# Normed activations staged in two small buffers, and rebuilt for the T tiles on GpSimd

## The edit

The normed input goes into two buffers of 704 columns (`u_tmp`, in rows 20 and 24 of `arena`), used in turn, instead of `ybuf`; from the third pair of tiles on VectorE waits until the low half of the pair before the last is made. In each layer's FFN GpSimd now adds the high and the low half of `u`, tile by tile, into rows 11 to 18 of `arena`, in the order 0, 4, 1, 5, ..., ahead of its sums of weight blocks. A T job waits for the two rows that it reads. The first T job moves from the 10th unit of the wave to the 11th, the other three from the 11th and 12th unit of the wave and the first plain unit to the gate unit of group 0, the gate unit of group 2 and the up unit of group 0 of the plain tile. The counts of `block_made` shift by the eight additions of each layer.

```diff
--- before.py
+++ after.py
@@ -166,6 +166,7 @@
             return arena[:, row, 0:2 * GW].rearrange("p (a t) -> p a t", a=2)
 
         h_tmp, part_h = pair(19), third(19, 2)
+        u_tmp = [pair(20), pair(24)]
         sq_y, sum_y = [third(23, 0), third(23, 1)], third(23, 2)
         rs_y, rs_t, rs = ([third(row, j) for row in (25, 24)] for j in range(3))
 
@@ -482,7 +483,7 @@
                 when = at[p - 1, "M6"] if p else start - 5
                 for name in ("A11", "A12", "A22"):
                     add_block(p, name, when, load, behind if name == "A22" else early)
-                base = place["pair"] * 4
+                base = place["pair"] * 4 + 8 * (layer + 1)
                 place["pair"] += 1
                 pool_jobs[layer].append((load, first, base))
                 when = at[p - 1, "M4"] if p else start - 2
@@ -561,8 +562,8 @@
             WAVE[b] = []
             for j in range(12):
                 WAVE[b].append(add_ffn_unit(wave[j % 4], j // 4))
-                if j > 8:
-                    add_t_job(WAVE[b][j], layer, j - 9)
+                if j == 10:
+                    add_t_job(WAVE[b][j], layer, 0)
             for half_ in range(2):
                 r0 = half_ * KF * P
 
@@ -571,8 +572,8 @@
                         v = add_ffn_visit(layer, half_, i, kind, home=home)
                         for g in range(3):
                             n = add_ffn_unit(v, g)
-                            if half_ == 0 and (kind, g) == ("gate", 0):
-                                add_t_job(n, layer, 3)
+                            if half_ == 0 and (kind, g) in (("gate", 0), ("gate", 2), ("up", 0)):
+                                add_t_job(n, layer, (("gate", 0), ("gate", 2), ("up", 0)).index((kind, g)) + 1)
                             if half_:
                                 guard[n] = guard["next"]
                 if half_ == 0:
@@ -835,8 +836,7 @@
             yield
             for j in range(4):
                 act.wait_ge(t_ready, KD + 4 * gg + j + 1)
-                act.activation(u[:, 0, 2 * j:2 * j + 2, cols(g)], ybuf[:, 2 * j:2 * j + 2, cols(g)],
-                               ACT.Copy).then_inc(u_hi, 1)
+                act.activation(u[:, 0, 2 * j:2 * j + 2, cols(g)], u_tmp[j % 2], ACT.Copy).then_inc(u_hi, 1)
                 yield
 
         def dve_chain(dve, chain, b, g):
@@ -851,8 +851,8 @@
 
             def low(j):
                 dve.wait_ge(u_hi, KD + 4 * gg + j + 1)
-                dve.tensor_tensor(u[:, 1, 2 * j:2 * j + 2, cols(g)], ybuf[:, 2 * j:2 * j + 2, cols(g)],
-                                  u[:, 0, 2 * j:2 * j + 2, cols(g)], ALU.subtract).then_inc(u_lo["dve"], 1)
+                dve.tensor_tensor(u[:, 1, 2 * j:2 * j + 2, cols(g)], u_tmp[j % 2], u[:, 0, 2 * j:2 * j + 2, cols(g)],
+                                  ALU.subtract).then_inc(u_lo["dve"], 1)
             root(0)
             yield
             if b == 0 and g == 0:
@@ -874,9 +874,11 @@
             root(1)
             yield
             for j in range(4):
+                if j > 1:
+                    dve.wait_ge(u_lo["dve"], KD - len(POOL_LO) + 4 * gg + j - 1)
                 for k in (2 * j, 2 * j + 1):
                     col = GN(*NORMS[b][1]) + k
-                    ins = dve.scalar_tensor_tensor(ybuf[:, k, cols(g)], hT[:, k, cols(g)], gains[:, col:col + 1],
+                    ins = dve.scalar_tensor_tensor(u_tmp[j % 2][:, k % 2, :], hT[:, k, cols(g)], gains[:, col:col + 1],
                                                    rs[1], ALU.mult, ALU.mult)
                 ins.then_inc(t_ready, 1)
                 if j:
@@ -1214,6 +1216,7 @@
             ahead, t13, t24 = two(11 + k + KD // 2), two(19), two(20)
             if k:
                 dve.wait_ge(hid_ready, t_free[n])
+            dve.wait_ge(block_made, 8 * layer + 2 * k + 2 + (len(pool_jobs[0]) * 4 if layer else 0))
             dve.tensor_tensor(t13, far, near, ALU.subtract).then_inc(evac["dve"], 1)
             dve.wait_ge(evac["dve"], t_turn[n])
             dve_links["t"].link(dve.tensor_tensor(t24[:, 0], ahead[:, 1], t13[:, 0], ALU.subtract))
@@ -1230,6 +1233,12 @@
 
         def pool_ffn(pool, layer):
 
+            gg = 3 * (2 * layer) + 2
+            done = 8 * layer + (len(pool_jobs[0]) * 4 if layer else 0)
+            u_made(pool, gg, KD - 1)
+            for j in range(KD):
+                k = j // 2 + j % 2 * (KD // 2)
+                pool.tensor_tensor(arena[:, 11 + k, :], u[:, 0, k, :], u[:, 1, k, :], ALU.add).then_inc(block_made, 1)
             for load, first, base in pool_jobs[layer]:
                 raw = raw_blocks[LOADS[load].raw == "both"]
                 a11, a12, a21, a22 = (raw[:, 4 * k:4 * k + 4, m, :] for k, m in ((0, 0), (1, 0), (0, 1), (1, 1)))
```

## The program it belongs to

```python
h = h + rmsnorm(mix, g[1])
h = h + rmsnorm(swiglu(rmsnorm(h, g[2]), w_gu[layer], w_down[layer]), g[3])

def swiglu(x, w_gu, w_down):
    gate, up = jnp.split(x @ w_gu, 2, axis=-1)
    return (jax.nn.silu(gate) * up) @ w_down
```

## The kernel as it stood

| what | value |
|---|---|
| median of 3 runs | 2788.1 us (2786.06 to 2790.42) |
| the profiled execution's own time | 2788.1 us |
| its span | 2786.5 us |
| TensorE matmul busy | 2671.2 us (96%) |
| VectorE busy | 1259.3 us (45%) |
| ScalarE busy | 1027.8 us (37%) |
| GpSimd busy | 441.9 us (16%) |
| TensorE's share of the chain that ended last | 88% |

### Its profile

How to read it: one execution, slowest core, us unless ns; L and a number is a source line. 1 busy time by engine, 2 the same in 40 slices (tenths; PEclk the granted TensorE clock), 3 DMA queues, 4 the chain that set the end, 5 groups by cost and what they waited for, 6 DMA issues and landing times.

```text
span 2786.5 us, 49505 instructions
## 1 busy us (share of the span) xinstructions
PE 2671.2 (96%) x20201; PEld 1898.5 (68%) x20201; DVE 1259.3 (45%) x2099; ACT 1027.8 (37%) x1889; POOL 441.9 (16%) x491
## 2 busy tenths in 40 slices
PE   7999898989999999999999999999989999999997
PEld 5666565655688668875567666666646886788764
DVE  5555542425854214445753434344468441154444
ACT  4454332324444213434433232323355342243332
POOL 3000013222032002212200101010101220122121
PEclk9999999999999999999999999999999999999998
DMA  7211269671211311134433322222411122111442
GB/s 242 61 39 41 72 217 318 227 261 59 73 62 31 90 40 62 61 120 125 103 75 55 70 56 71 57 67 61 154 57 65 48 59 66 37 62 47 146 120 83
DMA packets 256236, 261.76 MB, mean 94 GB/s; under 512 B 10420, under 2 KB 217562, under 8 KB 255372
## 3 DMA queue, kind: packets, MB, share of 16 engines
q1 hardware_dynamic: 231772, 166.10, 21.3%
q0 software_dynamic: 23664, 90.40, 9.2%
q10 hardware_dynamic: 576, 2.10, 0.2%
HBM read 223.10 MB, written 35.46 MB: 93 GB/s over the span
## 4 chain that ended last, share of the span: by engine, by line
PE 88%; DVE 5%; ACT 3%; issue 2%; DMA 2%; SPq 0%; POOL 0%; DVEq 0%; POOLq 0%; ACTq 0%
PE ps L370 46%; PE ps L1107 24%; PE ps L1911 2%; PE ps L1597 1%; PE ps L1899 1%; PE ps L2477 1%; PE ps L1676 1%; PE ps L2468 1%; PE ps L2446 1%; PE ps L2421 1%; DMA hT<-in_cache_v 1%; PE ps L2460 1%; DVE arena L865 1%; DVE hT L869 1%; DVE w_split L343 1%
## 5 line engine op out<-in xcount | busy, mean ns | idle before, releaser
L370 PE MATMUL ps<-u,w_split 128*128 128x352 f16 (+1 forms) x4752 | 755.7, 315 | 9.2 <-DVE arena L1561 3.8
L370 PEld LDWEIGHTS ps<-u,w_split 128*128 128x128 f16 (+1 forms) x4752 | 462.2, 99 | 263.0 <-issue 26.5
L370 PE MATMUL ps<-arena,w_split 128*128 128x352 f16 x3663 | 563.9, 314 | 4.1 <-DVE w_split L343 1.5
L370 PEld LDWEIGHTS ps<-arena,w_split 128*128 128x128 f16 x3663 | 358.3, 98 | 203.6 <-issue 10.9
L1107 PE MATMUL ps<-hT,w_split 128*128 128x264 f16 x3456 | 400.6, 276 | 3.2 <-ACT arena L1147 3.2
L1107 PEld LDWEIGHTS ps<-hT,w_split 128*128 128x128 f16 x3456 | 337.8, 98 | 54.9 <-issue 2.1
L343 DVE SCALAR_TENSOR_TENSOR w_split<-w_raw,w_split 128x1024 f16<-128x1024 f32 (+2 forms) x133 | 184.4, 1388 | 299.5 <-ACT w_split L327 299.0
L1107 PE MATMUL ps<-u,w_split 128*128 128x264 f16 x2592 | 303.4, 276 | 0.0
L1107 PEld LDWEIGHTS ps<-u,w_split 128*128 128x128 f16 x2592 | 253.6, 98 | 38.3
L327 ACT ACTIVATE w_split<-w_raw 128x1024 f16<-128x1024 f32 (+2 forms) x133 | 155.6, 1172 | 147.7 <-PE ps L370 95.7
L341 DVE SCALAR_TENSOR_TENSOR w_split<-arena,w_split 128x512 f16<-128x512 f32 x126 | 85.9, 724 | 103.9 <-ACT w_split L321 103.9
(11 more groups left out here) (390 smaller groups left out, 3058.0 us busy)
## 6 DMA issues: line engine op xcount, KB each, us to landing
w_raw<-in_w_down SPq DMA_DIRECT2D x58, 704.0 KB, 4.9
w_raw<-in_w_in SPq DMA_DIRECT2D x56, 512.0 KB, 7.9
arena<-in_w_gu SPq DMA_DIRECT2D x18, 1024.0 KB, 5.2
w_raw<-in_w_gu SPq DMA_DIRECT2D x18, 1024.0 KB, 5.2
hT<-in_cache_k SPq DMA_DIRECT2D x64, 256.0 KB, 4.1
hT<-in_cache_k POOLq DMA_DIRECT2D x64, 256.0 KB, 4.5
hT<-in_cache_v SPq DMA_DIRECT2D x64, 256.0 KB, 5.0
hT<-in_cache_v POOLq DMA_DIRECT2D x64, 256.0 KB, 5.6
```

The costliest lines, as they stand in the source:

```text
L370: ins = pe.matmul(ps[0:m, bank, 0:GW], split_of(v, wp)[:, k * w + col * P:k * w + col * P + m], x[:, xp, k0 + k, cols(g)], start=(k == 0 a ...
```

## A guess before measuring

TensorE was taken to bound this stretch. With none of its work removed, GpSimd's additions fitting into idle time and the new waits adding 1.4 us, the prediction was 2789.5 us, between 2785.0 and 2797.0.

## Timing with the edit

Change in run time: +0.94%.

The changed kernel takes 2815.1 us (median of 4 runs, 2813.1 to 2818.2), the kernel before 2789.2 us in the same comparison: ratio 1.0094, 95% interval 1.0081 to 1.0106. The time lies outside the predicted range and is slower.

A forecast was written before the change was run, and what follows sets the result against it.

The forecast's parts named there:

- the eight additions fit into GpSimd's idle time, and so cost nothing elsewhere: Before the feed-forward part: eight additions per layer, 2.195 us each, 17.6 in all, fit GpSimd's 48.96 us of idle time.
- The last T job was to end at 769, 6 us ahead of the first T product: After the first up unit, ending near 763.1: eviction 0.5 and job 5.2 us, end 769 against 764.9, before 775.61.
- slower case: At the first T product: VectorE work pushed later could delay TensorE 4 us per layer, ending at 2796 us; chance 0.22.
- The likeliest case: Whole kernel: time within 0.2% of the kernel before; chance 0.71.
- The two new waits in each chain were to cost 1.4 us: VectorE's norm chains: two waits at 0.15 us each, nine chains give 2.7 us, perhaps half on the path: +1.4 us.
- That TensorE sets the end here, and that nothing of its work is taken away: Second norm into feed-forward: six TensorE units take 21.64 us, first T product follows at 775.61 without idle time; no gain.

## Looking back

### Why the prediction was wrong

**The main cause.** The change adds, per layer, eight GpSimd additions that read SBUF, in a stretch where VectorE works almost without a break (31.5 of 35 us in the kernel before), for the most part on instructions with two SBUF inputs. Beside the additions the two weight splits ahead of the first T job take 3.02 and 3.20 us instead of 1.23, and the three differences of that job 2.6 to 3.2 us each instead of 0.7 to 1.25. So the low halves of the first T job start 10.5 us late, and everything queued behind them on VectorE, the weight split for the first T product (the first matmuls on what the T jobs make) included, moves with them. TensorE, never idle there before, waits 13.07 us in layer 0 and 13.09 us in layer 1; 10.5 of the 13.07 go with the additions, and 2.60 stay and belong to the T jobs' later places. Behind the pauses part of the first T product runs at 1.2 GHz (granted clock 0.74 over 10 us in layer 0), another 4.2 us in both layers. With the additions and the waits on them taken out and all else kept the kernel took 2794.8 us instead of 2815.1; with the additions replaced by memsets of the same rows, 2794.4; with the T jobs back in their old places but the additions kept, 2814.2. It is the reading that harms: a weight split that ran wholly beside memsets took 1.22 us.

**The step that failed: the eight additions fit into GpSimd's idle time, and so cost nothing elsewhere.** Their effect on VectorE was put at nothing, without a reason; it was 10.5 us of delay in layer 0, and about 20 us of the kernel's time. On GpSimd itself the forecast nearly held: 17.6 us were forecast, 21.7 came, they were over 11 us before GpSimd's next work, and the T jobs of layer 0 found their rows made. What was wrong was to look for a collision only on GpSimd's own timeline. The price of 2.195 us for one addition came from a place where VectorE read one of its inputs from PSUM. VectorE and then GpSimd in the kernel before, there:

```profile
29.62 1.31 DVE L738 SCALAR_TENSOR_TENSOR arena<-hT,gains,ps 128x1056 f32<-128x1056 f32 x1
...
35.66 2.53 DVE L738 SCALAR_TENSOR_TENSOR arena<-hT,gains,ps 128x1056 f32<-128x1056 f32 x2
...
35.76 2.20 POOL L719 TENSOR_TENSOR u<-arena,u 128x1056 f16<-128x1056 f32 x1 [1.44 <-ACT u L715]
```

VectorE keeps its pace beside GpSimd (two in 2.53 us, one with GpSimd idle in 1.31), so these rows say nothing of a VectorE that takes two inputs from SBUF. Rows that do were in the same trace, where GpSimd's sums of weight blocks meet the splits of weight blocks:

```profile
768.87 1.28 DVE L341 SCALAR_TENSOR_TENSOR w_split<-arena,w_split 128x512 f16<-128x512 f32 x1 [0.40 <-ACT w_split L321]
770.38 1.45 DVE L341 SCALAR_TENSOR_TENSOR w_split<-arena,w_split 128x512 f16<-128x512 f32 x1 [0.23 <-ACT w_split L321]
...
768.17 1.43 POOL L1239 TENSOR_TENSOR arena<-arena 128x512 f32<-128x512 f32 x1
769.68 1.60 POOL L1241 TENSOR_TENSOR arena<-arena 128x512 f32<-128x512 f32 x1
771.35 1.60 POOL L1243 TENSOR_TENSOR arena<-arena 128x512 f32<-128x512 f32 x1
```

The same split takes 0.69 us a few us later, with GpSimd idle.

The Trainium skill, SBUF — State Buffer, section "Who interferes with whom", says that a VectorE instruction with two SBUF inputs contends with a GpSimd instruction that reads SBUF and not with one that only writes it. The trace agrees: the weight split took 3.02 us beside additions and 1.22 beside memsets, and an instruction with one SBUF and one PSUM input took 0.51 beside additions.

**The last T job was to end at 769, 6 us ahead of the first T product; this failed too, by less.** With the moves alone its low halves ended at 774.4. The third job ran beside GpSimd's sums of weight blocks, and its two half-row differences and its low halves lost 4.0 us there (1.66 instead of 0.71 twice, 4.56 instead of 2.49). That is more than the 2.60 and 2.40 us that TensorE then waited in the two layers; but no run took this collision alone away, so as the cause of the waits it is argued and not shown. The prediction had a delay by VectorE work that was pushed later, without this collision, in its slower case, at 4 us per layer and 2796 us; the moves alone took 2794.4. The likeliest case should have carried it. The split ended 0.06 us ahead of its use, and the same 0.06 us lie between the two behind the pause in the changed kernel and in the one with the moves alone: it is the hand-over and no slack.

**The two new waits in each chain were to cost 1.4 us; that can't be told from nothing.** Two kernels that differ only in the staging buffers and their waits took 2794.8 and 2794.4 us. The estimate of 0.15 us for one wait was near what the rows show: from the start of a low half to the start of the next instruction 0.80 and 0.81 us before and 0.92 in the changed kernel, 0.11 to 0.12 more.

**That TensorE sets the end here, and that nothing of its work is taken away, held.** There was no idle time to win back in this stretch; the change could only lose.

### What to carry to other kernels

In this kernel GpSimd's idle time was free only for work that VectorE does not feel: memsets cost nothing, additions some 20 us. Before moving an elementwise operation there, list what VectorE does in the same stretch and price its two-input SBUF instructions from rows where both engines were busy, not from rows of either alone. And where an operand is ready just as TensorE needs it, every delay of the engine that makes it is a delay of the kernel, often with slower matmuls behind the pause (72 in 9.94 or 10.77 us instead of 8.27; behind one pause of 2.60 us they kept 8.27).

### What was not expected of the hardware

While the additions follow one another, VectorE gets about one two-input instruction through per addition, whatever its size: eight of them start beside the eight additions of layer 0, and eight in layer 1. Back to back, differences of 528 columns took 2.58 and 2.57 us (0.71 alone) and one of 1056 columns 3.23 (1.25 alone), beside additions of 2.56 us in the median; with the T jobs in their old places even a low half of 352 columns took 2.51 (0.52 alone). So short instructions lose most, by a factor of 3.6 against 2.6 for the two differences. GpSimd is lengthened too: its sums of weight blocks took 1.26 to 1.27 us with VectorE idle (from 793.49 us) and 1.61 to 2.22 beside the third T job, both in the changed kernel, and the additions took from 2.39 to 3.20.
